# Moving the Fourier branch to GpSimd and reordering weight and feature splits in a two-block transformer kernel

**Trace summary.** One profiled execution on the slowest core, in us unless ns is written; L12 is line 12 of the kernel. 1 busy time (PEld: TensorE's weight loads), 2 busy tenths in 40 slices (PEclk: granted clock), 3 DMA queues, 4 the chain that ended last, 5 costly groups with the idle time before them and its releaser, 6 DMA issues.

```text
span 1626.2 us, 22546 instructions
## 1 busy us (share of the span) xinstructions
PE 1572.2 (97%) x8459; PEld 1269.8 (78%) x8459; DVE 1108.4 (68%) x1839; ACT 834.9 (51%) x1527; POOL 267.5 (16%) x324
## 2 busy tenths in 40 slices
PE   8999999999999999999988999999999999999998
PEld 7667888787667888878846788888888886688886
DVE  5686899556867999655875744444433587689964
ACT  5556677445656666542354533333411544567753
POOL 2000011800003111800000001111272000001163
PEclk9999999999999999999999999999999999999999
DMA  8556866555569555561274433332232346656652
GB/s 276 177 181 191 224 186 199 185 189 168 195 234 265 160 166 168 194 195 58 79 250 113 132 107 100 104 99 85 102 130 97 102 146 207 152 164 191 191 194 82
DMA packets 267349, 261.72 MB, mean 161 GB/s; under 512 B 9025, under 2 KB 209009, under 8 KB 266602
## 3 DMA queue, kind: packets, MB, share of 16 engines
q1 hardware_dynamic: 262986, 246.15, 49.5%
q0 software_dynamic: 3968, 13.82, 2.6%
q10 hardware_dynamic: 288, 0.33, 0.1%
HBM read 259.12 MB, written 1.13 MB: 160 GB/s over the span
## 4 chain that ended last, share of the span: by engine, by line
PE 78%; DVE 13%; ACT 4%; DMA 2%; issue 2%; POOL 0%; SPq 0%; DVEq 0%; ACTq 0%; POOLq 0%
PE psv L584 55%; PE pss L584 19%; DVE wL L1353 3%; PE pss L634 2%; DMA ring<-in_w_up 1%; ACT scr L2208 1%; DVE scr L1550 1%; DVE scr L1549 1%; PE psv L634 1%; ACT wH L2063 1%; ACT scr L2063 1%; DVE hHL L1424 1%; DMA ring<-in_w_in 1%; DVE mx L1517 1%; DVE W L1415 0%
## 5 line engine op out<-in xcount | busy, mean ns | idle before, releaser
L584 PE MATMUL psv<-hHL,wH 128*128 128x512 f32 (+1 forms) x1952 | 634.6, 388 | 6.7 <-DVE hHL L1424 3.4
L1353 DVE TENSOR_TENSOR wL<-ring,wH 128x1024 fp32r<-128x1024 f32 (+2 forms) x364 | 449.2, 1238 | 226.0 <-ACT wH L2063 222.9
L2063 ACT ACTIVATE wH<-ring 128x1024 fp32r<-128x1024 f32 (+2 forms) x364 | 377.4, 1040 | 258.9 <-PE psv L584 204.5
L584 PE MATMUL psv<-hHL,wL 128*128 128x256 f32 (+1 forms) x1504 | 462.4, 307 | 0.0
L584 PEld LDWEIGHTS psv<-hHL,wH 128*128 128x128 f32 x1952 | 362.9, 188 | 89.4 <-DVE wL L1353 7.5
L584 PE MATMUL psv<-wH,hHL 128*128 128x512 f32 (+3 forms) x872 | 293.6, 386 | 5.6 <-DVE wL L1353 2.4
L584 PEld LDWEIGHTS psv<-hHL,wL 128*128 128x128 f32 x1504 | 282.8, 188 | 15.7
L584 PE MATMUL pss<-wH,hHL 128*128 128x512 f32 (+3 forms) x872 | 291.5, 384 | 0.9 <-ACT scr L2063 0.9
L584 PEld LDWEIGHTS psv<-wH,hHL 128*128 128x128 f32 x872 | 162.9, 188 | 44.4 <-DVE wL L1353 6.8
L584 PEld LDWEIGHTS pss<-wH,hHL 128*128 128x128 f32 x872 | 163.0, 188 | 33.4 <-issue 2.0
L1157 POOL TENSOR_TENSOR W<-scr 128x256 f32<-128x256 f32 (+1 forms) x88 | 82.8, 941 | 573.8 <-ACT scr L2270 573.8
(11 more groups left out here) (279 smaller groups left out, 1610.3 us busy)
## 6 DMA issues: line engine op xcount, KB each, us to landing
ring<-in_w_up SPq DMA_DIRECT2D x176, 512.0 KB, 5.1
ring<-in_w_mod SPq DMA_DIRECT2D x96, 512.0 KB, 4.8
ring<-in_w_down SPq DMA_DIRECT2D x88, 512.0 KB, 4.2
ring<-in_w_in SPq DMA_DIRECT2D x52, 512.0 KB, 4.6
ring<-in_w_out SPq DMA_DIRECT2D x32, 512.0 KB, 5.0
ring<-in_w_in SPq DMA_DIRECT2D x8, 384.0 KB, 5.8
W<-gate_scratch POOLq DMA_DIRECT2D x3, 1024.0 KB, 5.6
ring<-in_w_in SPq DMA_DIRECT2D x8, 288.0 KB, 6.8
```

Source lines behind the costliest of these rows:

```text
L584: return pe.matmul(o, a, b, start=start, stop=stop, skip_group_check=True)
L1353: v.tensor_tensor(lo, raw, hi.bitcast(F32), ALU.subtract).then_inc(piece_split, told("piece_split", p))
L2063: return ac.activation(o, i, ACT.Copy)
```

**Timings so far.**

| what | value |
|---|---|
| median of three runs | 1636.55 us |
| the profiled execution's own time | 1628.03 us |
| its span | 1626.2 us |
| TensorE busy | 1572.2 us, 97% |
| VectorE busy | 1108.4 us, 68% |
| ScalarE busy | 834.9 us, 51% |
| GpSimd busy | 267.5 us, 16% |
| mean granted TensorE clock | 0.994 |

**Task.**

```python
def first_block(x, ...):            # per layer
    h = rmsnorm(x, attn_norm[l])
    c_q, c_kv, k_r, q_d, k_d, v_d = jnp.split(h @ w_in[l], split_at, axis=-1)
    mixed = concat([mla_mixer(...), dilated_attention(...)])   # softmax attention, 8 + 8 heads
    x = x + mixed @ w_out[l]
    x = x + conv_ffn(rmsnorm(x, ffn_norm[l]), ...)             # (silu(g) * up) @ w_down

def fourier_mix(f, w):
    y = jnp.fft.fft2(fg, axes=(1, 3), norm='ortho').real       # over tokens and within groups
    return y.reshape(B, L, FOURIER_W) @ w

def second_block(x, ...):           # per layer, for x and (first layer) for the context
    attn_x = blocked_attention(q, k_all, v_all)                # grouped queries, softmax
    four_x = fourier_mix(px[..., F0:H0], w_fourier[i])
    hy_x = hyena_mix(...)
    mix_x = jnp.concatenate([attn_x, four_x, hy_x], axis=-1) @ w_out[i]
    x = x + ga1 * rmsnorm_2(mix_x, g_post_mix[i])
    yx = conv_ffn_2(rmsnorm_2(x, g_pre_ffn[i]) * (1.0 + sc2) + sh2, ...)
    x = x + ga2 * rmsnorm_2(yx, g_post_ffn[i])
```

**Modification.** GpSimd takes the ending of the Fourier branch, with the same operations on whole sides, which ScalarE and VectorE did in steps 1 to 3 of the attention. The split of an out weight piece in an attention step moves, on VectorE from ahead of the row maxima to behind the scaling, and on ScalarE from ahead of the exponentials to behind the copies of the transposed weights; only the first early step still has a softmax pair. In the feed-forward part GpSimd splits block 1 ahead of product 20 and block 2 ahead of product 21; before, block 1 came between the two products and block 2 behind them.

```diff
@@ ffn_products (GpSimd)
             for j in range(NJ - 2):
                 product(j)
             for j in range(NJ):
-                if j:
+                if j in (1, 2):
                     split(j)
-                if j < 2:
-                    product(NJ - 2 + j)
+                    product(NJ - 3 + j)
+                if j > 2:
+                    split(j)
@@ GpSimd, second block
+            def fourier_branch(ph, s):
+
+                c = slice(s * SEQ, (s + 1) * SEQ)
+                even, odd = fraw[:, s, :, 1:P], fraw[:, s, :, P + 1:SEQ]
+                gp.wait_ge(S_free, at("S_free", ph, "fo", s))
+                gp.tensor_tensor(fsum[:, s, :, 1:P], even, odd, ALU.add).then_inc(fourier_sum, mark("fourier_sum", ph, s, 0))
+                gp.tensor_tensor(fsum[:, s, :, SEQ - 1:P:-1], even, odd, ALU.subtract).then_inc(fourier_sum, mark("fourier_sum", ph, s, 1))
+                gp.wait_ge(fourier_sum, at("fourier_sum", ph, s, 1))
+                gp.tensor_copy(hH[:, 4:6, c], fsum[:, s, :, :]).then_inc(fourier_high, mark("fourier_high", ph, s))
+                gp.wait_ge(fourier_high, at("fourier_high", ph, s))
+                gp.tensor_tensor(hL[:, 4:6, c], fsum[:, s, :, :], hH[:, 4:6, c].bitcast(F32), ALU.subtract).then_inc(fourier_out, mark("fourier_out", ph, s))
...
                 load(gg[:, 0:sides, :], rows_of(gate_dram[l, 0], sides), "gate_in", ph, "mix")
+                for s in range(sides):
+                    fourier_branch(ph, s)
@@ attention (VectorE)
                     heads(p)
-                    if p < n and p in early[1]:
-                        splits_to(early[0], p - early[1][0])
                     for i in (2 * p, 2 * p + 1) if p < n else ():
...
                         ins.then_inc(probs_ready, told("probs_ready", ph, i))
+                    if p < n and p in early[1]:
+                        splits_to(early[0], p - early[1][0])
@@ second block (VectorE): queries(p) with the sums (p == 1) and the subtraction (p == 3) is taken out
-                attention(ph, units2[l], 1, MOD2[l]["pairs"], queries, early=...)
+                attention(ph, units2[l], 1, MOD2[l]["pairs"], lambda p: None, early=...)
@@ attention (ScalarE)
-                    if p < n and p in early[1]:
-                        splits_to(early[0], p - early[1][0])
                     for i in (2 * p, 2 * p + 1) if p < n else ():
...
                         copy(pT(j), bank("S", ph, "pT", j)).then_inc(S_free, mark("S_free", ph, "pT", j))
-                    if p == n and p in early[1]:
+                    if p in early[1]:
                         splits_to(early[0], p - early[1][0])
@@ second block (ScalarE): fourier_columns(i) with the rounding of the Fourier sums is taken out
-                attention(ph, units2[l], fourier_columns, ...)
+                attention(ph, units2[l], None, ...)
```

More of the change, by code:

```diff
@@ L2016, in _ @@
                     modulation_row(1, c)
[L2018 to L2033, removed]
+                attention(ph, units2[l], 1, MOD2[l]["pairs"], lambda p: None, early=(first_piece[ph, "out", 0], (7, 8, 9) if last else (11, 12, 13)))
                 if last:
@@ L2479, in _ @@
                     copy(fraw[:, s, :, :], b).then_inc(S_free, mark("S_free", ph, "fo", s))
[L2481 to L2487, removed]
+                attention(ph, units2[l], None, (first_piece[ph, "out", 0], (7, 8) if last else (11, 12)))
                 splits_to(first_piece[ph, "out", 0], 1)
```

**After the run.** New time over old: 0.9896, so faster.

The change made the kernel 17 us faster: 1618.33 us median of four runs (1613.10 to 1620.78) against 1633.85 us of four runs of the kernel before (1631.09 to 1637.88). The ratio is 0.9896 with a 95% interval of 0.9876 to 0.9915, so 14 to 20 us.

What follows compares the result with a forecast made beforehand. TensorE, busy for 97% of the span, bounds the kernel; gains of 6, 3 and 1.5 us make 10.5 us, less 2.5 us given back: 8 us below 1636.55, so 1628.5 us. The range is 1621 to 1635 us.

Steps and rivals of the forecast that it cites:

- The waits for the out weights' split: Last softmax pair of the attentions: the row maximum moves up about 1.8 us, winning 6 of 9.3 us of waits.
- The clock behind the waits: Last softmax pair: the forecast counted TensorE's idle time, 2.97 us at 1399.00, with no term for slower matmuls behind it.
- The Fourier branch: Softmax pairs of the attention: VectorE loses sums and subtraction to GpSimd, winning 3 of 6.5 us of waits for exponentials.
- GpSimd's feature splits: Feed-forward part: each split comes ahead of a product of 0.7 to 1.3 us, winning 1.5 of 2.4 us.
- Given back to streamed weights: Attentions: they also wait for streamed weights, so 2.5 us of the 10.5 us gain is given back.
- The other side: All four attentions: GpSimd's work slows VectorE, later split holds first out product, about 1 us each, 1640 us; slower chance 0.05.

**Why the forecast had the right sign and half the size.**

The main cause: the split of the out weights had stood between the last scores and their row maxima and made TensorE wait at the end of each attention, and after such a wait TensorE often ran at 1.2 GHz for some microseconds more. Moving that split alone brought 12.4 us (10.0 to 14.9) of the 17.0 us. The waits themselves are 6.2 us of it by the waits view (9.3 to 3.1 us). The rest is mostly the clock: filling four of TensorE's longest waits with matmuls that nobody reads, with every order of the kernel before kept, brought 7.0 us (4.4 to 9.6) and raised the mean granted clock from 0.992 to 0.997, and in the trace no wait ended sooner for it.

Point by point:

- *The waits for the out weights' split.* The forecast put the maximum about 1.8 us earlier and took 6 of 9.3 us. The waits fell by 6.2 us, in the last pair of the second block's layer two from 2.97 to 1.15 us. This term was right as far as it went.
- *The clock behind the waits: the step that failed.* The forecast priced a wait by its idle time alone and put the matmuls behind it at nothing. Their durations stood in a row that it quoted: 16 products with the values took 1.94 us behind the wait of 2.97 us, and take 1.09 us at full clock. Three traces with the split at its old place (the kernel before, and it with only one of the other two parts) take 8.2, 13.6 and 13.3 us longer at the ends of the four attentions than the two with the split moved (alone, and with the whole change). Of that 6.2 to 6.7 us are waits, so the half clock behind them is some 2 to 7 us, more or less by execution; the profiled execution that the forecast was read from was the one of the three with the least of it. The mean granted clock points the same way: over 29 runs of the kernel before, 0.001 of it goes with 1.08 us (95% interval 0.6 to 1.5), and the kernel with the split moved alone rose from 0.992 to 0.9967, which is 5.1 us by that slope, an estimate. With the 6.2 us of waits that is 11.3 us, inside the interval of that run. The 7.0 us of the filling also take in one wait that the moved split doesn't touch.
- *The Fourier branch.* The forecast took 3 us. Alone it measured 1.6 us, between 3.8 us faster and 0.5 us slower: not settled by the times. In the trace TensorE's longest wait there fell from 3.15 to 2.11 us. With this part alone the stretch around it took 1.8 us less, with the half clock still behind the wait; in the trace of the whole change 3.4 us less, because the half clock did not come.
- *GpSimd's feature splits: a mis-sized term.* The forecast took 1.5 of 2.4 us of waits. All of these waits went. Alone this part measured 3.8 us (1.1 to 6.4), and in both traces that have it the starts of the four down products take 2.5 us less, which is the whole row of waits and not a part of it.
- *Given back to streamed weights.* The forecast took 2.5 us off for this, from no row. The three parts alone add up to 17.8 us and the whole is 17.0 us; in the trace only the first block's layer two gave back some tenths of a us up to its up product.
- *The other side.* The feared slowdown, by GpSimd's work beside VectorE and a late split, cost TensorE nothing that shows. VectorE did slow down a little: two scalings beside GpSimd's Fourier work took 0.63 and 0.76 us where 0.49 us is usual, but GpSimd's share is done 47 us early. The moved split ends at 1393.1 us, when its product is due; the waits view shows 0.2 us in all for such a wait.

Added up by the timed runs, the forecast of 8 us missed 6.4 us at the out weights, 2.3 us at the feature splits and 2.5 us that were not given back, and took 1.4 us too much for the Fourier branch. That is 9.8 us; the shortfall is 9.0 us, and the 0.8 us between is the difference of the three parts and the whole.

On what such a stretch costs, the Trainium skill ("TensorE: Matmul & The Clock Gate", section "HAM oscillation — how this bites in real kernels") describes a wait, there for a DMA, with work at 1.2 GHz behind it, and prices the loss as half of the time at the lower clock. The traces here show a little less: a stretch of 3.4 us cost 1.2 to 1.6 us, one of 6.8 us 3.2 us and one of 10.2 us 3.7 us, between 0.35 and 0.48 of its length; TensorE also waits within some of these stretches.

**What to carry to other kernels.**

Price a wait of a busy TensorE by its idle time and by the durations of the matmuls behind it: if they are nearly twice as long as usual, the wait costs more than the waits view says. Here filling 11.5 us of waits with useless matmuls, with no wait made shorter, bought back 7.0 us; matmuls that outlasted their waits brought nothing clear of the noise. Put work that only a later stage needs, such as splitting its weights, behind the last step of a chain between engines and not into it. Before trusting two traces, hold the profiled executions against the spread of the timed runs and their mean granted clocks.

**What the runs showed of the hardware.**

The half clock behind a wait does not always come. The same wait of 1.76 us in an up product is followed by half clock in the trace of after (0.63 us for a matmul of 512 columns) and not in that of before (0.40 us). After:

```profile
525.95 0.50 PE L584 MATMUL psv<-hHL,wH 128*128 128x512 f32 x1 [1.76 <-DVE wL L1368]
...
527.28 0.63 PE L584 MATMUL psv<-hHL,wH 128*128 128x512 f32 x1
```

Before:

```profile
525.69 0.51 PE L584 MATMUL psv<-hHL,wH 128*128 128x512 f32 x1 [1.76 <-DVE wL L1353]
...
527.21 0.40 PE L584 MATMUL psv<-hHL,wH 128*128 128x512 f32 x1
```

So a single profile shows only a sample of these stretches; their number must be read from several executions.

TensorE also has two paces at the full granted clock. In the up products of layer one of the first block, where a matmul of 512 columns alternates with one of 256, a pair takes 0.347 us on average in the trace of before and 0.353 us in that of after, over the whole stretch. Groups of the stretch from 165 to 280 us, before:

```profile
L584 PE MATMUL psv<-hHL,wH 128*128 128x512 f32 x331 | 114.9, 394 | 0.0
```

After:

```profile
L584 PE MATMUL psv<-hHL,wH 128*128 128x512 f32 x324 | 114.7, 399 | 0.0
```

It is not the change: the kernel before with the fitted extra matmuls ran at the quick pace in its profile, the kernel before with GpSimd's splits alone at the slow one, and the kernel with the out weights' split moved alone at the slow one in the first block and the quick one at the end. Two such phases make 4.5 us. What sets the pace was not found, and the timed runs do not show which pace each had.
